# Stick-breaking weights: suffix sums by VectorE's scan in query-major layout, and a turn by TensorE

## The diff under test

For the four stick-breaking pairs the scores are now computed as queries by keys, as the other mixer's are. VectorE makes the softplus as before, then a scan over the 384 columns from the right (a multiplication by 0 or 1 from `restart`, which restarts or masks, and an addition), then the scores minus these sums. ScalarE takes the exponential at once and GpSimd masks one time. TensorE turns the three blocks of each head in place of the two multiplications, and ScalarE copies the turned weights. VectorE's sums of pairs 1 and 2 stand ahead of two unit copies in place of behind one of them, and those of pair 3 ahead of the copies of units 14 and 15. On GpSimd the masks of pairs 1, 2 and 3 stand earlier against the sums of weight blocks.

```diff
@@ GpSimd
             def mask(t, ready):
                 nc.gpsimd.affine_select(out=diagonal(t), in_=diagonal(t), compare_op=ALU.is_gt, fill=0.0, base=0,
-                                        pattern=[[0, 2], [1, P]], channel_multiplier=-1).then_inc(ready, 1)
-            def keep_masks(p):
-                for b in range(2):
-                    pool.wait_ge(softplus, 2 * p + b + 1)
-                    mask(att_s[:, b, :], keep_rd)
+                                        pattern=[[0, 2], [-1, P]], channel_multiplier=1).then_inc(ready, 1)
...
-            keep_masks(0)
+            weight_masks(0)
+            weight_masks(1)
             for h in range(2):
                 pool.wait_ge(gate_in[0][h], 16)
-            weight_masks(0)
             first_sums(GATE_SB)
-            keep_masks(1)
             pool.wait_ge(prod_ps, 5)
             pool.wait_ge(w_sum[VALUES], 2)
+            weight_masks(2)
             second_sums(GATE_SB)
-            weight_masks(1)
             third_sums(GATE_SB)
-            keep_masks(2)
+            weight_masks(3)
             for h in range(2):
                 pool.wait_ge(gate_in[1][h], 16)
             first_sums(GATE_MB)
-            weight_masks(2)
-            keep_masks(3)
-            weight_masks(3)
@@ ScalarE
-                        if p - 1 < SB_PAIRS:
-                            nc.scalar.activation(att_w[:, b, :], z, ACT.Exp).then_inc(weight_raw, 1)
-                        else:
-                            nc.scalar.activation(att_w[:, b, :], z, ACT.Copy).then_inc(probT_rd, 1)
+                        nc.scalar.activation(att_w[:, b, :], z, ACT.Copy).then_inc(probT_rd, 1)
...
+                    for b in range(2):
+                        act.wait_ge(below_rd, 2 * p + b + 1)
+                        nc.scalar.activation(att_s[:, b, :], att_s[:, b, :], ACT.Exp).then_inc(weight_raw, 1)
@@ VectorE
-                    V.scalar_tensor_tensor(out=att_s[:, b, :], in0=z_bank[(2 * p + b) % 4][:, 0:TRI], scalar=0.0,
-                                           in1=att_e[:, b, :], op0=ALU.max, op1=ALU.add).then_inc(softplus, 1)
+                    link(V.scalar_tensor_tensor(out=att_s[:, b, :], in0=z, scalar=0.0, in1=att_e[:, b, :], op0=ALU.max,
+                                                op1=ALU.add))
+                    V.tensor_tensor_scan(att_a[:, b, ::-1], restart[:, ::-1], att_s[:, b, ::-1], 0.0, ALU.mult, ALU.add
+                                         ).then_inc(suffix_rd, 1)
+                    dve.wait_ge(suffix_rd, 2 * p + b + 1)
+                    V.tensor_tensor(att_s[:, b, :], z, att_a[:, b, :], ALU.subtract).then_inc(below_rd, 1)
...
             for p in (1, 2):
-                later_units(range(3 * p + 5, 3 * p + 7))
+                later_units(range(3 * p + 5, 3 * p + 6))
                 stick_sum(p)
-                later_units(range(3 * p + 7, 3 * p + 8))
+                later_units(range(3 * p + 6, 3 * p + 8))
...
+            stick_sum(3)
             later_units(range(14, 16))
-            stick_sum(3)
             mixed(2)
@@ TensorE
                     if p < SB_PAIRS:
-                        pe.wait_ge(keep_rd, 2 * p + b + 1)
-                        mm(z[:, 0:TRI], neg_tri[:, :], a[:, :], start=False, stop=True, skip_group_check=True)
-                        ins = mm(z[:, P:T], neg_one[:, :], a[:, T:TRI], start=False, stop=True, skip_group_check=True)
+                        pe.wait_ge(weights_rd, 2 * p + b + 1)
                     else:
                         pe.wait_ge(prob_rd, 2 * (2 * (p - SB_PAIRS) + b + 1))
-                        for i in range(3):
-                            ins = tp(z[:, i * P:(i + 1) * P], a[:, i * P:(i + 1) * P], ident[:, :])
+                    for i in range(3):
+                        ins = tp(z[:, i * P:(i + 1) * P], a[:, i * P:(i + 1) * P], ident[:, :])
```

More of the change, by code:

```diff
@@ L129, in hybrid_layer @@
         ident = sb("ident", [P, P])
-        neg_tri = sb("neg_tri", [P, P])
+        restart = sb("restart", [P, TRI], BF16)
         neg_one = ring[:, 5, 7 * CH:7 * CH + P]
@@ L304, in hybrid_layer @@
         ln_rd = sem("ln_rd")
-        softplus = sem("softplus")
-        keep_rd = sem("keep_rd")
+        suffix_rd = sem("suffix_rd")
+        below_rd = sem("below_rd")
         mid_ps = sem("mid_ps")
@@ L578, in _ @@
             nc.gpsimd.memset(neg_one[:, :], -1.0).then_inc(consts, 1)
-            link(nc.gpsimd.memset(neg_tri[:, :], -1.0))
-            nc.gpsimd.affine_select(out=neg_tri[:, :], in_=neg_tri[:, :], compare_op=ALU.is_ge, fill=0.0, base=0,
-                                    pattern=[[-1, P]], channel_multiplier=1).then_inc(consts, 1)
+            link(nc.gpsimd.memset(restart[:, :], 1.0))
+            link(nc.gpsimd.affine_select(out=restart[:, 0:P], in_=restart[:, 0:P], compare_op=ALU.not_equal, fill=0.0,
+                                         base=1, pattern=[[1, P]], channel_multiplier=-1))
+            nc.gpsimd.affine_select(out=restart[:, P:TRI], in_=restart[:, P:TRI], compare_op=ALU.not_equal, fill=0.0,
+                                    base=1 - P, pattern=[[1, T]], channel_multiplier=-1).then_inc(consts, 1)
             nc.gpsimd.memset(ones_bf[:, :], 1.0).then_inc(consts2, 1)
@@ L612, in weight_masks @@
                     pool.wait_ge(weight_raw, 2 * p + b + 1)
-                    mask(att_w[:, b, :], weights_rd)
+                    mask(att_s[:, b, :], weights_rd)
             def weight_sum(g, n, a, b):
@@ L795, in _ @@
                         act.wait_ge(u_out, 16)
-                    if p >= 1:
-                        act.wait_ge(softplus, 2 * p)
                     small = []
@@ L1121, in stick_sum @@
                 for b in range(2):
+                    z = z_bank[(2 * p + b) % 4][:, 0:TRI]
                     dve.wait_ge(ln_rd, 2 * p + b + 1)
-                    V.scalar_tensor_tensor(out=att_s[:, b, :], in0=z_bank[(2 * p + b) % 4][:, 0:TRI], scalar=0.0,
-                                           in1=att_e[:, b, :], op0=ALU.max, op1=ALU.add).then_inc(softplus, 1)
+                    link(V.scalar_tensor_tensor(out=att_s[:, b, :], in0=z, scalar=0.0, in1=att_e[:, b, :], op0=ALU.max,
[4 more added lines that the diff above has]
+                    V.tensor_tensor(att_s[:, b, :], z, att_a[:, b, :], ALU.subtract).then_inc(below_rd, 1)
             def biased_scores(p):
@@ L1636, in scores @@
                 if p >= 2:
[L1637 to L1640, removed]
+                    pe.wait_ge(probT_rd, 2 * (p - 1))
                 pe.wait_ge(unit_rd, unit_no[(K_SB if sticks else K_MB, j)] + 1)
@@ L1647, in scores @@
                         k = qkT[r0:r0 + HEAD_DIM, (4 if sticks else 12) + j, :]
[L1648 to L1652, removed]
-                        else:
[L1654 to L1657, removed]
+                        if part == 0:
+                            ins = mm(z[:, 0:P], q[:, 0:P], k[:, 0:P], start=True, stop=True)
+                        else:
+                            ins = mm(z[:, P:TRI], q[:, P:T], k, start=True, stop=True)
                 ins.then_inc(z_ps, 1)
@@ L1664, in middle @@
                     if p < SB_PAIRS:
-                        pe.wait_ge(keep_rd, 2 * p + b + 1)
-                        mm(z[:, 0:TRI], neg_tri[:, :], a[:, :], start=False, stop=True, skip_group_check=True)
-                        ins = mm(z[:, P:T], neg_one[:, :], a[:, T:TRI], start=False, stop=True, skip_group_check=True)
+                        pe.wait_ge(weights_rd, 2 * p + b + 1)
                     else:
                         pe.wait_ge(prob_rd, 2 * (2 * (p - SB_PAIRS) + b + 1))
-                        for i in range(3):
-                            ins = tp(z[:, i * P:(i + 1) * P], a[:, i * P:(i + 1) * P], ident[:, :])
+                    for i in range(3):
+                        ins = tp(z[:, i * P:(i + 1) * P], a[:, i * P:(i + 1) * P], ident[:, :])
                 ins.then_inc(mid_ps, 1)
             def mix_values(p):
[L1676 to L1679, removed]
+                pe.wait_ge(probT_rd, 2 * (p + 1))
                 if p == 0:
```

## The computation

```python
def stick_breaking_attention(q, k, v):
    # A[t,s] = sigmoid(z_ts) * prod_{s<j<t} (1 - sigmoid(z_tj)), s < t
    ...
        z = jnp.einsum('bhqd,bhkd->bhqk', qi, k).astype(jnp.float32) * scale
        causal = key_pos[None, :] < q_pos[:, None]
        log_keep = jnp.where(causal, -jax.nn.softplus(z), 0.0)
        tail = lax.cumsum(log_keep, axis=3, reverse=True) - log_keep
        a = jnp.where(causal, jnp.exp(jax.nn.log_sigmoid(z) + tail), 0.0)
        return jnp.einsum('bhqk,bhkd->bhqd', a.astype(v.dtype), v)
...
def reference(...):
    proj = rmsnorm(h) @ w_in            # q, k, v of both mixers and both gates
    merged = sigmoid(g_sb) * (y_sb @ w_proj_sb) + sigmoid(g_mb) * (y_mb @ w_proj_moba)
    h = h + merged @ w_out
    h = h + moe_ffn(rmsnorm(h), ...)
    return rmsnorm(h, norm_final_g)
```

## Where the time went without the edit

| | |
|---|---|
| median of 3 runs | 1134.65 us (1134.47 to 1135.13) |
| profiled execution | 1134.32 us, span 1132.6 us |
| granted TensorE clock, mean | 0.993 |
| busy: TensorE matmul | 1073.5 us (95%) |
| busy: VectorE, ScalarE, GpSimd | 259.9, 151.1, 122.2 us |
| DMA | 437.30 MB, mean 386 GB/s |
| chain that ended last | TensorE 56%, DMA 40%, VectorE 2% |

### Profiler output for the unedited kernel

One profiled execution on the slowest core, in us unless ns is written; L12 is line 12 of the kernel. 1 busy time (PEld: TensorE's weight loads), 2 busy tenths in 40 slices (PEclk: granted clock), 3 DMA queues, 4 the chain that ended last, 5 costly groups with the idle time before them and its releaser, 6 DMA issues.

```text
span 1132.6 us, 14442 instructions
## 1 busy us (share of the span) xinstructions
PE 1073.5 (95%) x6022; PEld 451.5 (40%) x6022; DVE 259.9 (23%) x482; ACT 151.1 (13%) x315; POOL 122.2 (11%) x140
## 2 busy tenths in 40 slices
PE   8999999999999999999999999999999999999986
PEld 7676444633434333333333333333333333333322
DVE  2345756621111111111111112111210111111112
ACT  2233222320000000000000001000100000000002
POOL 1357592400000000000000000000000000000000
PEclk9999999999999999999999999999999999999999
DMA  9943238899999999999999999999999999999996
GB/s 321 346 184 150 88 136 352 353 370 428 426 428 435 427 428 428 431 429 432 429 432 435 428 429 435 427 429 433 434 428 429 432 433 428 432 426 428 426 424 255
DMA packets 36705, 437.30 MB, mean 386 GB/s; under 512 B 4488, under 2 KB 5568, under 8 KB 16992
## 3 DMA queue, kind: packets, MB, share of 16 engines
q1 hardware_dynamic: 34752, 435.44, 91.5%
q10 hardware_dynamic: 1920, 1.39, 0.5%
HBM read 435.76 MB, written 1.06 MB: 386 GB/s over the span
## 4 chain that ended last, share of the span: by engine, by line
PE 56%; DMA 40%; DVE 2%; issue 1%; ACT 0%; SPq 0%; POOL 0%; POOLq 0%
DMA ring<-in_w_down_dram 29%; PE bank L1905 19%; PE bank L1942 13%; DMA ring<-in_w_gate_up_dram 11%; PE bank L1583 9%; PE bank L1567 5%; PE bank L1878 2%; PE bank L1872 2%; PE bank L1933 1%; PE bank L1667 1%; PE bank L1893 0%; PE bank L1927 0%; PE bank L1692 0%; DMA resid<-in_x_dram 0%; PE bank L1527 0%
## 5 line engine op out<-in xcount | busy, mean ns | idle before, releaser
L1905 PE MATMUL bank<-ring,gates 128*64 128x512 f32 x2048 | 472.2, 604 | 16.8 <-DMA ring<-in_w_gate_up_dram 16.8
L1942 PE MATMUL bank<-ring,gates 128*64 128x512 f32 x1008 | 225.5, 595 | 26.1 <-DMA ring<-in_w_down_dram 25.9
L1905 PEld LDWEIGHTS bank<-ring,gates 128*64 128x64 f32 x2048 | 139.2, 138 | 261.8 <-issue 230.8
L1415 DVE TENSOR_SCALAR gates<-bank 128x512 f32<-128x512 f32 x31 | 21.4, 692 | 709.4 <-PE bank L1905 709.4
L1942 PEld LDWEIGHTS bank<-ring,gates 128*64 128x64 f32 x1008 | 71.1, 137 | 175.5 <-issue 140.2
L709 POOL COPY expert_sel<-expert_row 96x64 bf16 x32 | 7.5, 233 | 843.7 <-PE bank L1872 838.1
L619 POOL TENSOR_TENSOR ring<-ring 128x512 f32<-128x512 f32 x60 | 82.6, 1409 | 67.0 <-DVE ring L1072 34.9
L1872 PEld LDWEIGHTS bank<-onehot,qkT 128*128 128x128 bf16 x1488 | 52.2, 118 | 25.2 <-issue 25.2
L1878 PE MATMUL bank<-gates,scatter_w 64*128 64x512 f32 x248 | 61.6, 615 | 0.0
L929 ACT ACTIVATE gates<-gates 128x512 f32<-128x512 f32 x32 | 20.2, 630 | 279.4 <-DVE gates L1415 279.2
L1872 PE MATMUL bank<-onehot,qkT 128*128 128x64 bf16 x1488 | 55.5, 198 | 0.0
(11 more groups left out here) (257 smaller groups left out, 646.9 us busy)
## 6 DMA issues: line engine op xcount, KB each, us to landing
ring<-in_w_gate_up_dram SPq DMA_DIRECT2D x44, 4096.0 KB, 28.1
ring<-in_w_down_dram SPq DMA_DIRECT2D x59, 2048.0 KB, 21.1
ring<-in_w_gate_up_dram SPq DMA_DIRECT2D x39, 2048.0 KB, 14.4
ring<-in_w_in_dram SPq DMA_DIRECT2D x9, 2048.0 KB, 15.4
ring<-in_w_down_dram SPq DMA_DIRECT2D x7, 1024.0 KB, 25.4
ring<-in_w_out_dram SPq DMA_DIRECT2D x2, 2048.0 KB, 8.7
ring<-in_w_in_dram SPq DMA_DIRECT2D x4, 512.0 KB, 7.3
ring<-in_w_proj_sb_dram SPq DMA_DIRECT2D x1, 2048.0 KB, 7.9
```

The lines of the kernel that those rows point to most:

```text
L1415: V.tensor_scalar(gate_t, bank[4][:, :], SWIGLU_LIMIT, None, ALU.min).then_inc(gate_rd, 1)
L1905: ins = mm(bank[4 + i][SLOTS * c:SLOTS * (c + 1), :], xe[:, k, :], ring[:, base + k // 2, n0:n0 + CH], start=False, stop=k == KD - 1)
L1942: ins = mm(bank[to][SLOTS * c:SLOTS * (c + 1), :], rows, ring[:, place, j * D + c * CH:j * D + (c + 1) * CH], start=k == 0, stop=k == KD - 1)
```

## Measured

New time over old: 1.0023, so close to no change.

The kernel after takes 1137.14 us, the median of 12 runs (1135.44 to 1137.77); the kernel before took 1134.56 us beside it (12 runs, 1134.15 to 1135.17). The ratio is 1.0023, with a 95% interval of 1.0015 to 1.0030: slower by 2.6 us. The profiled execution took 1137.13 us, its span is 1135.4 us.

What follows compares the result with a forecast made beforehand. TensorE, busy almost without a gap through the four stick-breaking pairs, was taken as the bound. 4.5 us saved less a 3.3 to 4.3 us stall left 0.2 to 1.2, about 0.7 us less: 1133.9 us, range 1131.0 to 1136.6.

Steps and rivals of the forecast that it cites:

- What the turns save: Four stick-breaking pairs on TensorE: a middle of 1.93 us goes, a turn of 0.81 us comes, saving 4.5 us.
- Where the wait stands: First gate's first step, in pair 3: TensorE waits for unit 14's copy behind VectorE's sums, 3.3 to 4.3 us.
- What a wait costs: TensorE's stall in pair 3, 3.3 to 4.3 us, set against 4.5 saved, leaving 0.2 to 1.2 us.
- How it reaches the end: Stick-breaking pairs to kernel end: a microsecond TensorE gains or loses arrives nearly whole, as expert weights stream after its progress.
- The rival that was named: Turns of pairs 1 and 2: longer scan, exponential, mask chain holds each one or two us, about 1138 us; slower 0.17.

## Review

### Why the prediction was wrong

**The main cause.** The kernel became 2.6 us slower because TensorE waits 5.25 us ahead of the first gate's first step, for a unit copy (a product of the q and k projection that VectorE brings out of PSUM) which VectorE makes only after the sums of the last stick-breaking pair, pair 3, and because its granted clock falls from 2.4 to 1.2 GHz inside that wait, which stretches the step behind it from 3.5 to 5.7 us. With the wait filled by spare matmuls the clock held and the time fell from 1137.14 to 1135.26 us; with the copies ahead of the sums again, and pair 3's masks ahead of GpSimd's third weight sums, the wait was gone and the kernel took 1133.80 us.

**What the turns save: right.** The prediction took 1.93 us for a middle (the multiplications by triangles of -1 that go) and 0.81 for a turn, so 4.5 us for four pairs. The turns measured 0.75 to 0.81 us, the middles before 1.83 to 1.93, and the turns of pairs 0 to 2 caused no wait.

**Where the wait stands: right; how long: too short.** It was put at 3.3 to 4.3 us, from sums of 3.2 to 4.2 us for a pair, and measured 5.25. Alone, a pair does take 4.2 us (69.64 to 73.82 in pair 1), since a scan of 384 columns lasts 0.96 us beside 0.55 for the plain sum of that shape. The Trainium skill's page "DVE: opcode table, instruction layouts, handler registers and perf-mode slots", section "Datapath and trigger behaviour", says that the built-in scan runs at half throughput; the trace agrees, as the scan costs 0.41 us more than the plain sum, and 0.41 us is also what 384 columns cost at the plain rate (a TENSOR_TENSOR with one operand in PSUM takes 0.29, 0.41 and 0.56 us for 128, 256 and 384 columns). But in pair 3 the scans took 1.11 and 2.01 us and the pair 5.4, because GpSimd made its sums of weight blocks at the same time: with GpSimd kept from sums there the second scan took 0.96 us and the wait 4.20 us. The plain sums and the subtractions, which have one operand in PSUM, stayed at 0.54 to 0.56 us in all places. The Trainium skill's page "SBUF — State Buffer", section "Who interferes with whom", says that a VectorE instruction with two inputs in SBUF meets a GpSimd instruction that reads SBUF, and that one with at most one does not, unless it runs in a mode that uses both ports. The scan, which reads its restart mask and the softplus from SBUF, bears that out with 0.96 against 2.01 us. One input in SBUF is not always safe here: a TENSOR_SCALAR of 128x2 with one took up to 1.25 us beside GpSimd's sums and 0.17 without them, and no trace shows in which mode it ran.

**What a wait costs: the step that failed.** The prediction charged the wait at its own length, set 3.3 to 4.3 us of it against 4.5 saved and kept 0.2 to 1.2 us. It put at nothing what the wait does to TensorE's clock: the step behind it took 5.66 us in place of 3.53, 2.1 us more, and that alone is more than the gain that was forecast. The wait's own length, 1.0 to 1.9 us above the forecast, is the second and smaller term. With the clock held by spare matmuls, and the wait as long as it was, the kernel took 1135.26 us, inside the range of 1131.0 to 1136.6. The balance up to the other mixer's first scores is then -4.5 + 5.25 + 2.1, 2.9 us late, and 0.3 us of a later start of the values in this execution (39.80 against 39.51 us) stands beside it; the trace has 3.4 (111.27 against 107.89).

**How it reaches the end: nearly whole from the first expert on, as said; not before.** By the first expert the delay is 2.05 us, since the kernel before had a wait of 1.0 us for VectorE at the first gate's last step that a later TensorE no longer meets. At the last VectorE instruction it is 1.96 us. The 0.8 us by which the two spans differ beyond that lie behind the last VectorE instruction, where only stores are left; they were not followed. A gain fares worse than a loss: of 3.4 us gained by undoing both orders, 0.9 reached the end (below).

**The rival that was named** (turns of pairs 1 and 2 held up, 1138 us) came near the time by another road: those turns did not wait.

**What else the order hid.** VectorE's order alone, pair 3's sums ahead of the copies, cost nothing in the old kernel, where these sums take 1.0 us (1134.70 us). The new layout with the copies ahead of pair 3's sums, and pair 3's masks ahead of GpSimd's third weight sums, has the other mixer's first scores at 104.52 us in place of 107.89, 3.4 us gained, and yet took 1133.80 us: at the first gate's last step TensorE then waited 2.1 us for VectorE, whose instructions are stretched beside an unbroken run of GpSimd sums, and the clock fell again. With that wait filled with spare matmuls the kernel took 1132.66 us. So the layout is worth 2.1 us here once the clock is held, less than half of the 4.5 that its TensorE work saves. Of the rest, 0.7 us go to the turn's wait for GpSimd's mask and 1.1 to the longer wait for VectorE (2.1 us in place of 1.0); the last 0.6 were not followed.

### What to carry to other kernels

Where one engine is busy without a gap, work moved to another engine is paid at the next place where the first waits for the second: look up which copy or sum stands behind the new work in the slower engine's order, and price it with what runs beside it, not with its duration alone. Charge a wait of TensorE of some microseconds with the clock too, by rows of a step at either level (3.5 and 5.7 us here); the clock fell in or behind four of the six unfilled waits of 2 us and more that are told of here. And when a wait is removed, follow the time that is gained to the next wait of the same engine, for it may be spent there.

### What the runs showed of the hardware

- The granted clock fell to 1.2 GHz in or just behind waits of 5.25, 4.20, 2.84 and 2.10 us, and stayed at 2.4 GHz through waits of 1.0 us and, in one trace, of 2.59 and 2.3 us. A wait filled with spare matmuls kept it at 2.4 GHz.
- The scan of 128x384 float32 with a bfloat16 mask took 0.96 us alone, 1.11 and 2.01 us beside GpSimd's sums; a TENSOR_SCALAR of 128x2 took 0.17 us alone and up to 1.25 beside them.
- Putting GpSimd's sums off by one place in its order, which shortened the wait at hand by 1.05 us, made the kernel 3.6 us slower (1140.78 against 1137.14 us).
